# ScalarE and VectorE: bank evacuation ahead of the weight split in the slot of a unit's last tile

### What is the reference?

```python
def first_block(x, ...):
    h = rmsnorm(x, norm_w)
    u_pool, g_pool, q, kc, vc, k_sel, v_sel, k_win, v_win, g_nsa, g_br = split(h @ w_in)
    y_a = (pool_mixer(u_pool, pool_mix, pool_scale) * silu(g_pool)) @ w_pool_out
    o   = nsa_attention(rope(q), compressed, selected and windowed keys/values, sigmoid(g_br))
    y_b = (o * silu(g_nsa)) @ w_nsa_out
    gm  = sigmoid(h @ w_merge + b_merge)
    return rmsnorm(x + (gm[0] * y_a + gm[1] * y_b) @ w_out)

def second_block(x, mem, ...):
    xn = rmsnorm(x)
    u_conv, qkv, q_mem, gates = split(xn @ w_in_2)
    y  = [conv_module(u_conv) @ w_conv_out, chunk_attention(qkv) @ w_attn_out,
          memory_attention(q_mem, rmsnorm(mem) @ w_mem_kv) @ w_mem_out]
    h  = x + sum(sigmoid(gates + gate_b)[i] * y[i]) @ w_o
    up = causal_dwconv(rmsnorm(h) @ w_up, width 3)
    val, gt = split(up)
    return rmsnorm(h + (silu(gt) * val) @ w_down)
```

### What was edited?

In the main loops of ScalarE and VectorE the split of tile t+2 moves behind the evacuation of slot t. In a slot whose tile is not the last of its unit there is no evacuation, and the order there is as it was; the steps beside the slot stay last. Nothing else is changed: waits, buffers, instructions and their sizes are the same. For a unit that the engine does not evacuate itself (its name is not in that engine's `evac`) the engine's order does not change either.

```diff
@@ ScalarE
             for t in range(N_TILES):
-                if SLOTS <= t + LOOK < N_TILES:
-                    split(t + LOOK)
                 name, i = units[tiles[t][1]][:2]
                 if t == LAST[name, i] and name in evac:
                     if (name, i) in wide:
@@
                         bank, full = bank_of(name, i)
                         e.wait_ge(S["tile"], full)
                         evac[name](i, halves(bank))
+                if SLOTS <= t + LOOK < N_TILES:
+                    split(t + LOOK)
                 for name, i in beside[t]:
```

### What did one profiled run look like?

The page is one execution under the profiler, slowest core; times in us unless marked ns, Lnnn a source line. Parts: engine busy times, 40 slices in busy tenths (PEclk is TensorE's granted clock), DMA queues, the critical chain, the costliest instruction groups (busy, mean ns, idle before and its releaser), DMA issues.

```text
span 2676.5 us, 41028 instructions
## 1 busy us (share of the span) xinstructions
PE 2620.1 (98%) x17876; PEld 2423.1 (91%) x17876; DVE 1591.8 (59%) x1649; ACT 1232.5 (46%) x1464; POOL 280.9 (10%) x282
## 2 busy tenths in 40 slices
PE   6999999999999999999999999999999999999998
PEld 6989999999999888989889999999788888888886
DVE  6545565444455655699755454555567764577754
ACT  3444354444443445464554344344455543455543
POOL 3600021001100010172000000000011100011100
PEclk8999999999999999999999999999999999999999
DMA  6566545445455755545544545556555555555553
GB/s 212 181 214 200 168 142 163 153 142 169 147 166 180 267 173 205 173 158 193 171 159 154 173 158 171 179 180 208 191 198 191 191 184 196 190 189 184 183 187 139
DMA packets 413555, 480.65 MB, mean 180 GB/s; under 512 B 7872, under 2 KB 357696, under 8 KB 413120
## 3 DMA queue, kind: packets, MB, share of 16 engines
q1 hardware_dynamic: 406512, 464.00, 52.8%
q10 hardware_dynamic: 5840, 10.88, 1.2%
q0 software_dynamic: 1024, 3.15, 0.4%
HBM read 473.80 MB, written 4.19 MB: 179 GB/s over the span
## 4 chain that ended last, share of the span: by engine, by line
PE 92%; DVE 6%; ACT 1%; issue 1%; DMA 0%; DVEq 0%; ACTq 0%
PE bank L584 23%; PE bank L586 23%; PE bank L585 23%; PE bank L647 12%; PE bank L648 6%; DVE conv_y L1743 2%; DVE w_lo L1396 1%; DVE sq L1597 1%; ACT w_hi L883 0%; PE bank L737 0%; PE bank L799 0%; PE bank L822 0%; PE bank L750 0%; PE bank L658 0%; PE bank L735 0%
## 5 line engine op out<-in xcount | busy, mean ns | idle before, releaser
L1396 DVE TENSOR_TENSOR w_lo<-w_raw,w_hi 128x2048 fp32r<-128x2048 f32 (+1 forms) x442 | 1001.8, 2268 | 757.3 <-ACT w_hi L883 756.8
L883 ACT ACTIVATE w_hi<-w_raw 128x2048 fp32r<-128x2048 f32 (+3 forms) x445 | 837.0, 1883 | 566.7 <-PE bank L586 487.9
L647 PE MATMUL bank<-hn,w_hi 128*128 128x512 f32 x1408 | 494.6, 397 | 0.0
L584 PE MATMUL bank<-h_hi,w_hi 128*128 128x256 f32 x1552 | 444.4, 286 | 14.2 <-DVE h_lo L1400 14.2
L585 PE MATMUL bank<-h_lo,w_hi 128*128 128x256 f32 x1552 | 440.7, 284 | 0.0
L586 PE MATMUL bank<-h_hi,w_lo 128*128 128x256 f32 x1552 | 440.7, 284 | 0.0
L584 PE MATMUL bank<-xn_hi,w_hi 128*128 128x256 f32 x1408 | 403.4, 287 | 8.9 <-DVE w_lo L1396 8.9
L585 PE MATMUL bank<-xn_lo,w_hi 128*128 128x256 f32 x1408 | 399.6, 284 | 0.0
L586 PE MATMUL bank<-xn_hi,w_lo 128*128 128x256 f32 x1408 | 399.5, 284 | 0.0
L648 PE MATMUL bank<-hn,w_lo 128*128 128x256 f32 x1408 | 393.5, 280 | 0.0
L647 PEld LDWEIGHTS bank<-hn,w_hi 128*128 128x128 f32 x1408 | 265.1, 188 | 63.8
(11 more groups left out here) (361 smaller groups left out, 4027.5 us busy)
## 6 DMA issues: line engine op xcount, KB each, us to landing
w_raw<-w_in SPq DMA_DIRECT2D x168, 1024.0 KB, 5.0
w_raw<-w_up SPq DMA_DIRECT2D x88, 1024.0 KB, 4.9
w_raw<-w_down SPq DMA_DIRECT2D x40, 1024.0 KB, 5.1
w_raw<-w_merge SPq DMA_DIRECT2D x32, 1024.0 KB, 5.5
w_raw<-w_nsa_out SPq DMA_DIRECT2D x16, 1024.0 KB, 5.4
w_raw<-w_out SPq DMA_DIRECT2D x16, 1024.0 KB, 5.4
w_raw<-w_mem_kv SPq DMA_DIRECT2D x16, 1024.0 KB, 5.4
w_raw<-w_o SPq DMA_DIRECT2D x16, 1024.0 KB, 5.1
```

Source lines behind the costliest of these rows:

```text
L584: e.matmul(dst, a, b, start=first, stop=True, skip_group_check=True)
L647: e.matmul(bank[:, :], hi[:, kk, cols], mv.both[:, a + kk, :], start=a + kk == 0, stop=True, skip_group_check=True)
L883: e.activation(hi, src, ACT.Copy).then_inc(S["w_hi"], 1)
L1396: e.tensor_tensor(lo, src, hi.bitcast(F32), ALU.subtract).then_inc(S["w_lo"], 1)
```

### How long did it take before?

| | |
|---|---|
| time, median (2 runs, 2678.3 to 2681.5) | 2679.9 us |
| profiled execution: its own time / its span | 2678.31 us / 2676.5 us |
| TensorE matmul busy | 2620.1 us, 98% of the span |
| VectorE busy | 1591.8 us, 59% |
| ScalarE busy | 1232.5 us, 46% |
| GpSimd busy | 280.9 us, 10% |
| chain that ended last | TensorE 92%, VectorE 6%, ScalarE 1% |
| mean granted TensorE clock | 0.991 |

### What happened to the run time?

The kernel now needs 2.3% more time.

The changed kernel takes 2738.8 us (2 runs, 2738.74 to 2738.79) against 2679.9: ratio 1.0229, 95% interval 1.0204 to 1.0253. It is slower by 59 us.

A forecast was written before the change was run, and what follows sets the result against it. TensorE, busy for 98% of the span, was taken to bound the kernel. Stall terms summed to 65 us, taken as 58 for overlap, giving 2738 us, with 2703 to 2785 in 8 of 10 cases.

The forecast's parts named there:

- w_hi of ScalarE: Its 1.91 us, with 2.31 us of w_lo, makes a split of 4.22 us within one 5.76 us tile.
- yb and y: Attention output and last branch's output: two VectorE operations and merged_hi come first; 1 us stall, 16 times, 16 us.
- Short mix tiles: Before a tile of 4 triples (1.4 us) the next split comes 4 us late, 4 times: 16 us.
- The two short cmp units: Before these units with 2.9 us tiles the split comes 3 us late each: 6 us.
- upool: Pool mixer units: 2.9 us wait for VectorE ahead of pooled_hi; a stall of 3 us, 4 times: 12 us.
- rope: Units whose evacuation needs three VectorE operations: 0.4 us lost, 12 times, 5 us.
- the convolution's stretch: VectorE is nearly full there and loses its lead of a tile: 6 us.
- the gate units: 40 units where ScalarE only copies or takes tanh and the split just fits: 0.1 us each, 4 us.
- most units lose about nothing: Where ScalarE only copies or takes one or two tanh (0.6 to 0.95 us), the split just fits in the tile.
- The listed terms: The stalls forecast unit by unit across the kernel, summed to 65 us, of which some overlap.

### Why was the prediction right?

The forecast was 2738 us, slower by some 58; measured 2738.8. The mechanism was right. That the sum comes within 1 us of the time is luck: errors of several us in its terms cancel.

- **The main cause, shown.** The split of tile t+2 used to start while TensorE was on tile t and had two tiles of time. Behind the evacuation it starts after tile t and has one tile, 5.76 us. TensorE's wait for w_lo rose from 9.4 to 39.5 us. With the new order in only 30 of the 209 units (a unit is one block of output columns, evacuated together), those whose evacuation on ScalarE waits for VectorE or that stand ahead of a short tile, the kernel took 36 us more; with the new order in all the others, 20 us more; together 56 of 59.
- **Which engine.** The forecast put w_hi of ScalarE into the chain as a full term. With VectorE's order changed alone only 15 of the 59 us come: w_hi is then ready early, and the chain at yb ends 5.2 us after the tile's end, not 6.5. (yb are the eight units of the attention branch's output product.) Late buffers for the DMA are not the main cause: VectorE's late w_lo alone frees them late, too. ScalarE's order cannot be changed alone: its evacuation at yb would wait for VectorE, and VectorE for the w_hi that ScalarE makes only behind that evacuation, so that neither would go on.
- **The terms.** yb and y, the output product of the last branch of the second block, were put at 16 us and measured 13 (0.8 us each, not 1). Short mix tiles: 16 forecast, a stall of 4 us behind each of the four; about 13 measured, and not in that way. The tile behind came late at the first and the last of them only, by 3.6 and 2.9 us; at the other two nothing was lost, and behind one of these TensorE had 3.8 us of attention matmuls to do. The rest is 2.2 us behind the evacuation of the last mix unit, and 4.5 us of matmuls at half clock, in three tiles behind stalls of this stretch. The two short cmp units: 6 and 7.3. These carried the sum. Too high were upool, the pool mixer's four units, whose evacuation crosses to VectorE and back (12 forecast, 4.9 measured: two of the four units lost next to nothing), rope (5, measured none apart from the two units ahead of cmp: its chain ends 5.6 us after the tile, just inside 5.76), the convolution's stretch (6, measured about 2) and the gate units (4, measured 1.5). The listed terms give 42 us, not 65.
- **The step that failed:** "most units lose about nothing" where ScalarE only copies. The split itself does fit there. But the engines run in order, and the steps beside the slot stand behind the split that now waits: at the four mk units the row norm came late, and TensorE waited up to 5.2 us for x_scaled before its transposes. (The mk units are the four of the memory's key product.) That stretch lost 11 us in the full change, and the kernel 9 us when the order of the mk units alone was changed. The first two gate units of the second block, beside the attention heads, lost 7.9 us in the same way, 4.8 of it in waits for the scores, and the last unit ahead of yb 3.2 us, in a longer wait for o_lo (2.8 to 5.5 us). On the other side, the tile behind the third wout unit (the first block's last product) became 5.5 us shorter: TensorE's wait of 2.7 us for that unit's evacuation is gone, as it no longer stands behind a split, and so is the half clock at which the tile ran before. With the 42 us of the listed terms these make 59 of the 60.5 us.
- **A term that was missing:** TensorE's clock. Its busy time is up by 15.9 us with the same matmuls. It is inside the stretches above, not on top of them. The mean granted clock fell from 0.991 to 0.987; with two levels, 1 and 0.5, that is 2 x 0.009 x 2676 = 48 us at half clock before and 2 x 0.013 x 2737 = 71 us after, so some 23 us more, worth up to 12 us (an estimate, with the means rounded to three places). The stalls themselves, 44.6 us of idle time, are fewer than the 65 that were summed. No run isolates what the clock cost in all; the part on the hardware has its price in one tile.

The Trainium skill, TensorE: Matmul & The Clock Gate, Terms, prices a throttled stretch at its length times the share of pulses that are withheld, which is a half here. The trace agrees in size: half of 23 us lies inside the 15.9 us by which TensorE's busy time grew.

### What carries over to other kernels?

In a software pipeline of in-order engines, count for every slot the time from the event that starts a chain to the one that needs it: a swap of two steps that removes no work can take a whole tile of slack away, and what no longer fits is paid at each occurrence. Put the step that can run early ahead of the step that must wait for the end of the current tile, and look for the slots where the chain crosses engines twice or where the next tile is short. Steps queued behind the delayed one are part of the price even where the delayed one itself is in time.

### What did the runs show of the hardware?

TensorE's granted clock fell to half at some of the longer stalls. Two stretches of the changed kernel (length, busy time and count by engine, then the granted clock, DMA share, GB/s), on either side of the 4.25 us wait for x_scaled that ended at 1058.1:

```profile
1052.00:1058.40 6.40, 2.15 (x19) 1.95 (x18) 4.07 (x4) 3.62 (x5) 0.00 (x0) 1.00 0.98 394
1058.50:1062.00 3.50, 3.50 (x19) 3.50 (x18) 0.65 (x1) 0.00 (x0) 0.00 (x0) 0.51 0.90 304
```

The clock was 1.00 (2.4 GHz) in the stretch that holds the wait and 0.51, that is the level of 1.2 GHz, in the 3.5 us of solid work behind it. The eight transposes at 1058.1 took 1.60 us together where they took 1.09 before. So such a stall is paid a second time, in slower matmuls after it.

It is not so at every stall, nor in every execution. The stalls of 0.6 to 0.9 us at yb and at the last branch's y brought no such fall: over seven of those at yb the clock was 1.00.

```profile
841.00:922.00 81.00, 76.48 (x624) 75.06 (x624) 42.53 (x32) 25.85 (x19) 0.00 (x0) 1.00 0.53 173
```

And behind the third wout unit TensorE waited 2.72 us for the evacuation in the kernel before, and 2.72 us again in the run with only the mk units changed, where this part of the program is the same. The 6.4 us behind that wait, in the kernel before and then in that run:

```profile
958.40:964.80 6.40, 6.35 (x15) 4.99 (x16) 3.90 (x6) 5.16 (x8) 2.53 (x2) 0.51 0.50 164
958.40:964.80 6.40, 6.39 (x28) 5.30 (x29) 3.89 (x6) 6.19 (x8) 2.56 (x2) 1.00 0.51 164
```

At half clock TensorE did 15 matmuls where it did 28 at full, and was done with the unit 2.9 us later. So a difference of a few us between two single executions can be the clock's alone. Why it fell in the one and not in the other stays open.

GpSimd's three multiplications beside the first upool unit (L1915) took 3.86 us before, where VectorE's w_lo ran at the same time (that one w_lo took 2.86 us against 2.29 as a rule), and 1.81 us after, where the new order had put that w_lo behind the evacuation and nothing of the kind ran beside them. Before:

```profile
315.08 3.86 POOL L1915 TENSOR_TENSOR scores<-scores,stats 128x512 f32<-128x512 f32 x3 [178.31 <-DVE stats L1662]
```

After:

```profile
324.50 1.81 POOL L1915 TENSOR_TENSOR scores<-scores,stats 128x512 f32<-128x512 f32 x3 [187.56 <-DVE stats L1662]
```

The Trainium skill, SBUF — State Buffer, Terms, has VectorE and GpSimd compete for one pair of SBUF ports, one of them blocked while the other's instruction runs; both engines being slower when they overlap agrees with a shared port. Over all sixteen attention heads the multiplications of this line fell from 60.8 to 39.2 us, most of the fall of GpSimd's busy time from 280.9 to 256.8 us. None of TensorE's longer waits, before or after, is put down to GpSimd.
